# A hybrid decoder layer on 8 cores: x fetched in merged runs, both spreads in front of half b, the first h_hi halved

## The chip, the cores and the metric

The kernel runs on one Trainium2 chip, the same program on all 8 cores, each with its own inputs. The time is that of the slowest core in device microseconds, from launch to end. A core has TensorE (PE, matmuls into PSUM banks), VectorE (DVE), ScalarE (ACT), GpSimd (POOL) and SyncE (SP, which here only issues transfers), and 16 DMA engines that bring data from HBM. They meet through semaphores.

## What is computed

One layer of a decoder at batch 1, 512 tokens and width 1024, in float32. It first forms the modulated, normalised input h, and projects it:

```python
shift, scale, gate = jnp.split(jax.nn.silu(c) @ w_ada + b_ada, 3, axis=-1)
h = rms_norm(x, g_pre) * (1.0 + scale[:, None, :]) + shift[:, None, :]
proj = h @ w_in
...
y = jnp.concatenate([y_fox, y_nsa], axis=-1) @ w_out
return x + gate[:, None, :] * rms_norm(y, g_post)
```

Between the two stand two groups of attention heads (8 with a forget gate, 8 with compressed, selected and windowed keys). `rms_norm` divides each token by the root of its mean square plus 1e-6. The change touches only the way to h.

## The kernel before

Every core computes the keys and values of all 512 tokens, and the queries, gates and output of its own 64. x lies transposed: `xT` is 128 partitions x 8 chunks (`KD`) x 512 tokens, and h is made chunk by chunk as `h_hi` plus a remainder `h_lo`, so that a product takes three matmuls (hi by hi, hi by lo, lo by hi). Weights are split in the same way (`w_hi` on ScalarE, `w_lo` on GpSimd). In HBM each row of `in_xT` holds the 512 tokens and behind them the core's own 64 once more (`XW` = 576 columns).

The start, in order:

- SP issues five transfers of x (`XPARTS`: chunks 0-1, 2-3, 4-5, 6, 7; line 293), and then the units of `UNITS` into the 11 slots of `raw` (line 299): per chunk two units "ada" of 512 KB (the two halves of w_ada for that chunk) and one "w6" of 384 KB (columns of w_in for six products). A slot is filled again once its unit has been released. The own tokens' columns `x_own` come in a transfer of their own behind ("w6", 4) (line 303, 1024 runs of 256 B), small tables (`kon`, `cs`, `csq`) behind ("w6", 5), and `wng`, `w2k`, `w2v`, `bf` behind ("w6", 6).
- ScalarE squares the even chunks (line 380), VectorE the odd ones (line 564), TensorE sums them over partitions (line 936). VectorE takes the variances out (line 574), GpSimd raises them to -0.5 in two instructions, for tokens 0-255 and 256-511 (line 336). TensorE spreads the four columns of roots over `RSTD_BANK` (`spread_roots`, line 896).
- For each chunk c, `ada(c)` multiplies silu(c) by the two ada units (`ada_half`, line 905; called half a and half b below), VectorE copies the result (`ada_copy`, line 569), `columns` transposes it (line 924), and VectorE makes `shift` and `amul` from it (lines 586-590).
- VectorE multiplies chunk 0 of `xT` by `RSTD_BANK` (line 604). ScalarE makes `h_hi` of it with `shift` and `amul` (line 393), VectorE `h32` (line 596) and `h_lo` (line 599).
- TensorE then runs the six products of each chunk: for chunks 0 and 1 in the lines 983, 987 and 992, with the next `ada` between them, from chunk 2 on by `mm3` (lines 881-883).

In front of the first product TensorE does this:

```python
pe.wait_ge(silc_done, 1)
ada_half(0, 0)
pe.wait_ge(root_done, 1)
spread_roots(range(2))
ada_half(0, 1).then_inc(ada_ready, 1)
pe.wait_ge(root_done, 2)
spread_roots(range(2, NT)).then_inc(rstd_ready, 1)
columns(0)
keep_awake(4)
```

`keep_awake(n)` is n matmuls on data that nobody reads. VectorE's order there is `ada_copy(0)`, then the wait for `rstd_ready` and the multiplication of chunk 0, then `modulation(0)` and `cut_h(0)`. The first product waits for `hi_done` (w_hi of its weights) and `h_hi_done`.

Of the kernel before, what the change touches and what calls it, by code (L numbers as in the profile page):

```python
# [24 lines left out]
P = 128  # L25
# [74 lines left out]
def core_program(nc, d):  # L100

    with ExitStack() as ctx:
# [66 lines left out]
        with ExitStack() as early:  # L169
            xT = sb("xT", [P, KD, SEQ], F32, early)  # L170
            rstd = sb("rstd", [P, SEQ], F32, early)
            own_sq = sb("own_sq", [P, OWN], F32, early)
            ada_sb = sb("ada_sb", [P, 2 * P], F32, early)
            ada_col = sb("ada_col", [P, 2], F32, early)
            var = sb("var", [P, NT + 1], F32, early)
            rstd_col = sb("rstd_col", [P, NT + 1], F32, early)
            ident32 = sb("ident32", [P, 32], F32, early)
            with ExitStack() as stats:

                sq_even = sb("sq_even", [P, 2, SEQ], F32, stats)  # L180
                sq_odd = sb("sq_odd", [P, 2, SEQ], F32, stats)
            x_own = sb("x_own", [P, KD, OWN], F32, early)
            h32 = sb("h32", [P, SEQ], F32, early)
# [17 lines left out]
        with ExitStack() as ffs:  # L201
# [5 lines left out]
        raw_landed = [sem(f"raw_landed{i}") for i in range(NRAW)]  # L207
        cols_in, kon_in, cs_in, small_in, mask_in, rows_in, xres_in, ng_in, xo_in = (sem(n) for n in (
            "cols_in", "kon_in", "cs_in", "small_in", "mask_in", "rows_in", "xres_in", "ng_in", "xo_in"))
        x_in = [sem(f"x_in{i}") for i in range(len(XPARTS))]  # L210
# [80 lines left out]
        def _(sp):  # L291
            for i, (k0, k1) in enumerate(XPARTS):
                sp.dma_start(xT[:, k0:k1, :], d["xT"][:, k0:k1, 0:SEQ]).then_inc(x_in[i], 16)  # L293
            for n, u in enumerate(UNITS):
# [4 lines left out]
                sp.dma_start(raw[:, n % NRAW, 0:w], d[kind][i]).then_inc(raw_landed[n % NRAW], 16)  # L299
                if u == ("w6", 4):  # L300

                    sp.wait_ge(var_done, NT)
                    sp.dma_start(x_own[:, :, :], d["xT"][:, :, SEQ:XW]).then_inc(xo_in, 16)
                if u == ("w6", 5):
                    sp.dma_start(kon[:, P:K_END], d["consts"][:, P:K_END]).then_inc(kon_in, 16)
                    sp.dma_start(cs[:, :, :], d["rope_k"]).then_inc(cs_in, 16)
                    sp.dma_start(csq[:, :, :], d["rope_q"]).then_inc(cs_in, 16)
                if u == ("w6", 6):
                    sp.dma_start(wng[:, :, :], d["w_ng"]).then_inc(ng_in, 16)
# [61 lines left out]
        def _(act):  # L371
# [4 lines left out]
            for j in range(KD // 2):  # L376
                act.wait_ge(x_in[XPIECE[2 * j]], 16)
                if j >= 2:
                    act.wait_ge(sq_summed, 2 * j - 3)
                act.activation(sq_even[:, j % 2, :], xT[:, 2 * j, :], ACT.Square).then_inc(even_done, 1)  # L380

# [7 lines left out]
            for c in range(KD):  # L389
                high(c)  # L390
                act.wait_ge(xn_done, c + 1)
                act.wait_ge(mod_done, 2 * c + 2)
                act.activation(h_hi[:, c, :], xT[:, c, :], ACT.Identity, bias=shift[:, c:c + 1], scale=amul[:, c:c + 1])\  # L393
                   .then_inc(h_hi_done, 1)
                if c == 0:
                    act.activation(rstd[:, :], RSTD_BANK[:, :], ACT.Copy).then_inc(rstd_done, 1)
                if c == 5:
                    act.wait_ge(xo_in, 16)
                    act.activation(sq_odd[:, 0, :].rearrange("p (k t) -> p k t", k=KD), x_own[:, :, :], ACT.Square)\
                       .then_inc(osq_own, 1)  # L400
# [143 lines left out]
        def _(dve):  # L544
# [14 lines left out]
            for j in range(KD // 2):  # L559
                dve.wait_ge(x_in[XPIECE[2 * j + 1]], 16)  # L560
                if j >= 2:
                    dve.wait_ge(sq_summed, 2 * j - 2)
                x_odd = xT[:, 2 * j + 1, :]
                dve.tensor_tensor(sq_odd[:, j % 2, :], x_odd, x_odd, ALU.mult).then_inc(odd_done, 1)
# [14 lines left out]
            def normalise(c):  # L579
                dve.wait_ge(rstd_done, 1)  # L580
                dve.tensor_tensor(xT[:, c, :], xT[:, c, :], rstd[:, :], ALU.mult).then_inc(xn_done, 1)

# [10 lines left out]
            def cut_h(c):  # L593
                dve.wait_ge(mod_done, 2 * c + 2)
                dve.wait_ge(xn_done, c + 1)
                dve.tensor_scalar(h32[:, :], xT[:, c, :], amul[:, c:c + 1], shift[:, c:c + 1], ALU.mult, ALU.add).then_inc(h32_done, 1)
                dve.wait_ge(h32_done, c + 1)
                dve.wait_ge(h_hi_done, c + 1)
                dve.tensor_tensor(h_lo[:, c, :], h32[:, :], h_hi[:, c, :].bitcast(F32), ALU.subtract).then_inc(h_cut, 1)


            ada_copy(0)
            dve.wait_ge(rstd_ready, 1)
            dve.tensor_tensor(xT[:, 0, :], xT[:, 0, :], RSTD_BANK[:, :], ALU.mult).then_inc(xn_done, 1)
            for c in range(KD):
# [12 lines left out]

            dve.wait_ge(xo_in, 16)
            dve.wait_ge(rstd_ready, 2)  # L620
# [257 lines left out]
        def _(pe):  # L878
# [86 lines left out]
            pe.wait_ge(ident_in, 16)  # L965
            pe.wait_ge(silc_done, 1)
            ada_half(0, 0)
            pe.wait_ge(root_done, 1)
            spread_roots(range(2))
            ada_half(0, 1).then_inc(ada_ready, 1)  # L970
            pe.wait_ge(root_done, 2)
            spread_roots(range(2, NT)).then_inc(rstd_ready, 1)
            columns(0)
            keep_awake(4)


            for c in range(2):
                pe.wait_ge(hi_done, c + 1)
                pe.wait_ge(h_hi_done, c + 1)
                for i in range(6):  # L980
# [494 lines left out]
```

## Time and profile before

| | |
|---|---|
| median of 3 runs | 173.69 us (173.49 to 195.24) |
| the profiled execution | 172.44 us, of which the span of its slowest core, core 6, is 170.4 us |
| spans of the cores | 168.4 to 170.4 us |
| TensorE | 94% of the span busy, 1213 matmuls |
| VectorE, ScalarE, GpSimd | 52%, 38%, 30% |
| bytes moved by DMA | 39.81 MB in 15134 packets |

A span runs from a core's first to its last instruction. The time of an execution also holds the launch, so it is some 2 us more. Times in the views are us from the start of that core's span. Of TensorE's clock the profile prints the granted share of 2.4 GHz: 1.00 is 2.4 GHz, 0.50 is 1.2 GHz.

### The profile page before, as it was taken

What the parts mean: (1) busy time and instruction counts of PE and PEld (TensorE: products, weight loads), DVE (VectorE), ACT (ScalarE), POOL (GpSimd) and SP (SyncE); (2) the same over time, 40 slices, a digit from 0 to 9 for tenths busy, and PEclk for the clock granted to TensorE, in tenths of its full rate; (3) what the DMA queues carried; (4) which work ended last, traced back from release to release, by engine and by line L of the source; (5) the groups of instructions that cost most, each with busy time, mean ns of one, the idle gap of its engine ahead of it and who ended that gap; (6) DMA issues with size and microseconds to landing.
All of it is one profiled execution on the core that took longest, in us unless ns stands there. A gap on an engine that the chain in (4) does not pass through costs nothing.

```text
span 170.4 us, 3135 instructions; the slowest of 8 cores (168.4 to 170.4 us)
## 1 busy us (share of the span) xinstructions
PE 159.8 (94%) x1213; PEld 115.0 (67%) x1213; DVE 88.2 (52%) x188; ACT 64.7 (38%) x129; POOL 51.5 (30%) x44
## 2 busy tenths in 40 slices
PE   6775999999999999999999999999999999999990
PEld 6652766667766775368899887777787866556650
DVE  0332545674466449967950035895883377106312
ACT  3140333333133129725141253459837243145120
POOL 3003444263440503799943060323343000000001
PEclk9999599999999999999999999999999999999996
DMA  4899999999999995799967294034842989995001
GB/s 87 231 300 317 366 307 343 325 291 285 294 332 329 347 340 184 203 274 300 343 230 213 25 347 129 0 125 124 307 147 105 270 268 316 329 323 224 0 0 63
DMA packets 15134, 39.81 MB, mean 234 GB/s; under 512 B 3088, under 2 KB 3600, under 8 KB 15120
## 3 DMA queue, kind: packets, MB, share of 16 engines
q1 hardware_dynamic: 14832, 39.51, 73.1%
q10 hardware_dynamic: 288, 0.11, 0.4%
q8 instruction: 9, 0.15, 0.4%
q14 instruction: 5, 0.04, 0.1%
HBM read 39.35 MB, written 0.26 MB: 232 GB/s over the span
## 4 chain that ended last, share of the span: by engine, by line
PE 63%; issue 22%; DMA 7%; SPq 2%; ACT 1%; DVE 1%; POOL 1%; POOLq 0%; ACTq 0%
PE bank L881 14%; PE bank L883 12%; PE bank L882 12%; DMA raw<-in_ada 7%; PE bank L905 5%; PE bank L1023 4%; PE bank L1072 2%; PE bank L987 2%; PE bank L983 2%; PE bank L1207 2%; SPq L293 2%; PE bank L992 2%; PE bank L1181 2%; PE bank L1226 1%; PE bank L924 1%
## 5 line engine op out<-in xcount | busy, mean ns | idle before, releaser
L343 POOL TENSOR_TENSOR w_lo<-raw,w_hi 128x768 fp32r<-128x768 f32 (+2 forms) x24 | 39.1, 1635 | 51.2 <-ACT w_hi L387 51.1
L881 PE MATMUL bank<-w_hi,h_hi 128*128 128x264 f32 (+1 forms) x64 | 23.0, 359 | 0.0
L881 PE MATMUL bank<-h_hi,w_hi 128*128 128x512 f32 x52 | 21.7, 417 | 0.0
L882 PE MATMUL bank<-w_lo,h_hi 128*128 128x264 f32 (+1 forms) x64 | 21.6, 337 | 0.0
L883 PE MATMUL bank<-w_hi,h_lo 128*128 128x264 f32 (+1 forms) x64 | 21.6, 337 | 0.0
L387 ACT ACTIVATE w_hi<-raw 128x768 fp32r<-128x768 f32 (+2 forms) x24 | 16.5, 696 | 11.9 <-DMA raw<-in_w 7.8
L883 PE MATMUL bank<-h_hi,w_lo 128*128 128x512 f32 x52 | 20.4, 393 | 0.0
L882 PE MATMUL bank<-h_lo,w_hi 128*128 128x512 f32 x52 | 20.4, 392 | 0.0
L1023 PE MATMUL bank<-raw,h_own 128*64 128x512 f32 x64 | 16.0, 607 | 0.0
L393 ACT ACTIVATE h_hi<-xT,shift,amul 128x512 fp32r<-128x512 f32 x8 | 6.5, 816 | 24.7 <-DVE amul L590 24.7
L495 ACT ACTIVATE pT<-bank 128x512 f32<-128x512 f32 x12 | 7.2, 596 | 18.1 <-PE bank L1207 18.1
L881 PEld LDWEIGHTS bank<-w_hi,h_hi 128*128 128x128 f32 x64 | 12.0, 188 | 2.7 <-POOL w_lo L343 1.0
L883 PEld LDWEIGHTS bank<-w_hi,h_lo 128*128 128x128 f32 x64 | 12.0, 188 | 1.3
L882 PEld LDWEIGHTS bank<-w_lo,h_hi 128*128 128x128 f32 x64 | 12.1, 189 | 1.0
L881 PEld LDWEIGHTS bank<-h_hi,w_hi 128*128 128x128 f32 x52 | 9.8, 188 | 3.5 <-issue 2.1
L367 POOL TENSOR_TENSOR rstd_o<-ssq,mhalf 128x1 f32<-128x1 f32 x1 | 0.6, 552 | 36.6 <-DVE ssq L869 36.6
L883 PEld LDWEIGHTS bank<-h_hi,w_lo 128*128 128x128 f32 x52 | 9.8, 188 | 2.2
L931 PE MATMUL bank<-q_bd 128*128 128x128 f32 x44 | 9.3, 384 | 1.6 <-POOL q_bd L329 1.6
L882 PEld LDWEIGHTS bank<-h_lo,w_hi 128*128 128x128 f32 x52 | 9.8, 188 | 1.4
L905 PE MATMUL bank<-raw,silc 128*32 128x256 f32 x128 | 9.1, 396 | 1.7 <-DMA raw<-in_ada 1.7
L770 DVE SCALAR_TENSOR_TENSOR gacc<-raw,silc,gacc 128x1024 f32<-128x1024 f32 x7 | 10.1, 1441 | 0.1
L931 PEld LDWEIGHTS bank<-q_bd 128*128 128x128 f32 x44 | 8.5, 289 | 2.1 <-POOL q_bd L329 1.6
(204 smaller groups left out, 257.4 us busy)
## 6 DMA issues: line engine op xcount, KB each, us to landing
raw<-in_ada SPq DMA_DIRECT2D x16, 512.0 KB, 13.1
raw<-in_wq SPq DMA_DIRECT2D x8, 512.0 KB, 14.7
raw<-in_gate SPq DMA_DIRECT2D x8, 512.0 KB, 3.7
raw<-in_wz SPq DMA_DIRECT2D x8, 512.0 KB, 8.1
raw<-in_wo SPq DMA_DIRECT2D x8, 512.0 KB, 10.0
raw<-in_w SPq DMA_DIRECT2D x8, 384.0 KB, 12.5
raw<-in_w2nd SPq DMA_DIRECT2D x8, 260.0 KB, 8.6
raw<-in_fv SPq DMA_DIRECT2D x8, 256.0 KB, 5.3
```

The lines of the kernel that those rows point to most:

```text
L293: sp.dma_start(xT[:, k0:k1, :], d["xT"][:, k0:k1, 0:SEQ]).then_inc(x_in[i], 16)
L343: pool.tensor_tensor(w_lo[:, s, 0:w], raw[:, UNIT[u] % NRAW, 0:w], w_hi[:, s, 0:w].bitcast(F32), ALU.subtract).then_inc(split_done, 1)
L387: act.activation(w_hi[:, n % NSPLIT, 0:w], raw[:, UNIT[u] % NRAW, 0:w], ACT.Copy).then_inc(hi_done, 1)
L393: act.activation(h_hi[:, c, :], xT[:, c, :], ACT.Identity, bias=shift[:, c:c + 1], scale=amul[:, c:c + 1])\
L495: act.activation(pT[:, s % 2, :], PT_BANK[:, :], ACT.Copy).then_inc(pt_copied, 1)
L770: dve.scalar_tensor_tensor(gacc[:, :], src, silc[:, 0, k:k + 1], gacc[:, :], ALU.mult, ALU.add)\
L881: pe.matmul(dst, l_hi, r_hi, start=start, stop=False)
L882: pe.matmul(dst, l_hi, r_lo, start=False, stop=False)
L883: return pe.matmul(dst, l_lo, r_hi, start=False, stop=stop)
L905: last = pe.matmul(ADA_BANK[32 * j:32 * j + 32, 0:2 * P], silc[:, 0, k:k + 1].to_broadcast([P, 32]), w[:, 256 * j:256 * j + 256], start=(h ...
L931: pe.matmul(AWAKE_BANK[:, 0:P], q_bd[:, 0, :], q_bd[:, 0, :], start=True, stop=True)
L1023: last = pe.matmul(dst[HD * h:HD * h + HD, :], h_own[:, k, :], w[:, 512 * h:512 * h + 512], start=(k == 0), stop=(k == KD - 1))
```

## The change

x comes with its own tokens' columns: each of the five transfers now takes all 576 columns of its chunks, as one run per partition (4608 B for two chunks, 2304 B for one) where it took 2048 B per chunk. The separate transfer of `x_own`, its semaphore and the waits on it are gone. The tables that went behind ("w6", 5) now go behind ("w6", 7), and those behind ("w6", 6) behind ("wq", 0). On TensorE two `keep_awake` matmuls stand ahead of half a, and all four spreads ahead of half b. On VectorE the multiplication of chunk 0 stands ahead of `ada_copy(0)`. The first `h_hi` is halved: ScalarE makes tokens 0-255, VectorE tokens 256-511, and all later waits on `h_hi_done` count one more.

```diff
         with ExitStack() as early:
-            xT = sb("xT", [P, KD, SEQ], F32, early)
+            xT = sb("xT", [P, KD, XW], F32, early)
+            x_own = xT[:, :, SEQ:XW]
...
             for i, (k0, k1) in enumerate(XPARTS):
-                sp.dma_start(xT[:, k0:k1, :], d["xT"][:, k0:k1, 0:SEQ]).then_inc(x_in[i], 16)
+
+                sp.dma_start(xT[:, k0:k1, :].rearrange("p k t -> p (k t)"), d["xT"][:, k0:k1, :].rearrange("p k t -> p (k t)"))\
+                  .then_inc(x_in[i], 16)
...
-                if u == ("w6", 4):
-
-                    sp.wait_ge(var_done, NT)
-                    sp.dma_start(x_own[:, :, :], d["xT"][:, :, SEQ:XW]).then_inc(xo_in, 16)
-                if u == ("w6", 5):
+                if u == ("w6", 7):
                     sp.dma_start(kon[:, P:K_END], d["consts"][:, P:K_END]).then_inc(kon_in, 16)
...
-                if u == ("w6", 6):
+                if u == ("wq", 0):
                     sp.dma_start(wng[:, :, :], d["w_ng"]).then_inc(ng_in, 16)
...
-                act.activation(h_hi[:, c, :], xT[:, c, :], ACT.Identity, bias=shift[:, c:c + 1], scale=amul[:, c:c + 1])\
+
+                n = SEQ // 2 if c == 0 else SEQ
+                act.activation(h_hi[:, c, 0:n], xT[:, c, 0:n], ACT.Identity, bias=shift[:, c:c + 1], scale=amul[:, c:c + 1])\
                    .then_inc(h_hi_done, 1)
...
             def cut_h(c):
                 dve.wait_ge(mod_done, 2 * c + 2)
                 dve.wait_ge(xn_done, c + 1)
-                dve.tensor_scalar(h32[:, :], xT[:, c, :], amul[:, c:c + 1], shift[:, c:c + 1], ALU.mult, ALU.add).then_inc(h32_done, 1)
+                if c == 0:
+                    n = SEQ // 2
+                    dve.scalar_tensor_tensor(h_hi[:, 0, n:SEQ], xT[:, 0, n:SEQ], amul[:, 0:1], shift[:, 0:1].to_broadcast([P, SEQ - n]),
+                                             ALU.mult, ALU.add).then_inc(h_hi_done, 1)
+                dve.tensor_scalar(h32[:, :], xT[:, c, 0:SEQ], amul[:, c:c + 1], shift[:, c:c + 1], ALU.mult, ALU.add).then_inc(h32_done, 1)
                 dve.wait_ge(h32_done, c + 1)
-                dve.wait_ge(h_hi_done, c + 1)
+                dve.wait_ge(h_hi_done, c + 2)
...
+            dve.wait_ge(rstd_ready, 1)
+            dve.tensor_tensor(xT[:, 0, 0:SEQ], xT[:, 0, 0:SEQ], RSTD_BANK[:, :], ALU.mult).then_inc(xn_done, 1)
             ada_copy(0)
-            dve.wait_ge(rstd_ready, 1)
-            dve.tensor_tensor(xT[:, 0, :], xT[:, 0, :], RSTD_BANK[:, :], ALU.mult).then_inc(xn_done, 1)
...
             pe.wait_ge(silc_done, 1)
+            keep_awake(2)
             ada_half(0, 0)
             pe.wait_ge(root_done, 1)
             spread_roots(range(2))
-            ada_half(0, 1).then_inc(ada_ready, 1)
             pe.wait_ge(root_done, 2)
             spread_roots(range(2, NT)).then_inc(rstd_ready, 1)
+            ada_half(0, 1).then_inc(ada_ready, 1)
             columns(0)
             keep_awake(4)
...
                 pe.wait_ge(hi_done, c + 1)
-                pe.wait_ge(h_hi_done, c + 1)
+                pe.wait_ge(h_hi_done, c + 2)
```

Below are the instructions in program order. The line numbers of the changed kernel are its own. On TensorE, between the last square sums and the first product, before the change (`raw,silc` is a half of ada, `kon,rstd_col` the spreads, `q_bd` the matmuls of `keep_awake`):

```order
L936 MATMUL bank<-sq_even,ones 32x128 x4
L936 MATMUL bank<-sq_odd,ones 32x128 x4
L905 MATMUL bank<-raw,silc 32x256 x4
L896 MATMUL bank<-kon,rstd_col 128x128 x2
L905 MATMUL bank<-raw,silc 32x256 x4
L896 MATMUL bank<-kon,rstd_col 128x128 x2
L924 MATMUL bank<-kon,ada_sb 128x128 x2
L931 MATMUL bank<-q_bd 128x128 x4
L983 MATMUL bank<-h_hi,w_hi 128x512 x6
```

and in the changed kernel:

```order
L938 MATMUL bank<-sq_even,ones 32x128 x4
L938 MATMUL bank<-sq_odd,ones 32x128 x4
L933 MATMUL bank<-q_bd 128x128 x2
L907 MATMUL bank<-raw,silc 32x256 x4
L898 MATMUL bank<-kon,rstd_col 128x128 x4
L907 MATMUL bank<-raw,silc 32x256 x4
L926 MATMUL bank<-kon,ada_sb 128x128 x2
L933 MATMUL bank<-q_bd 128x128 x4
L986 MATMUL bank<-h_hi,w_hi 128x512 x6
```

Two matmuls of `keep_awake` now stand ahead of half a, and the second pair of spreads has moved ahead of half b.

On VectorE, from the last of the variances to the normalisation of chunk 1, before the change:

```order
L574 ISA var 128x1
L569 COPY ada_sb<-bank 128x256
L604 TENSOR_TENSOR xT<-xT,bank 128x512
L586 TENSOR_REDUCE ada_col<-bank 128x2
L588 TENSOR_SCALAR shift<-ada_col,vecT 128x1
L590 TENSOR_SCALAR amul<-ada_col,bscale,vecT 128x1
L596 TENSOR_SCALAR h<-xT,amul,shift 128x512
L599 TENSOR_TENSOR h_lo<-h,h_hi 128x512
L581 TENSOR_TENSOR xT<-xT,rstd 128x512
```

and in the changed kernel:

```order
L573 ISA var 128x1
L606 TENSOR_TENSOR xT<-xT,bank 128x512
L568 COPY ada_sb<-bank 128x256
L585 TENSOR_REDUCE ada_col<-bank 128x2
L587 TENSOR_SCALAR shift<-ada_col,vecT 128x1
L589 TENSOR_SCALAR amul<-ada_col,bscale,vecT 128x1
L597 SCALAR_TENSOR_TENSOR h_hi<-xT,amul,shift 128x256
L599 TENSOR_SCALAR h<-xT,amul,shift 128x512
L602 TENSOR_TENSOR h_lo<-h,h_hi 128x512
L580 TENSOR_TENSOR xT<-xT,rstd 128x512
```

The multiplication by the bank now comes ahead of the copy of ada, and one instruction of 256 columns for `h_hi` has come ahead of `h32` (printed as h).

## Rows read from the trace of the kernel before

**Rows 1.** The page: granted TensorE clock, tenths, in 40 slices of 4.26 us.

```profile
PEclk9999599999999999999999999999999999999996
```

**Rows 2.** Spans of cores, and mean granted TensorE clock.

```profile
core 1: 169.6 us, clock 0.990
...
core 4: 170.1 us, clock 0.986
...
core 6: 170.4 us, clock 0.981
```

**Rows 3.** Waits of TensorE over the whole span, core 6 (total, times, longest).

```profile
PE bank L905 <- DMA raw<-in_ada: 1.7, 2, 1.2
...
PE bank L983 <- ACT h_hi L393: 0.4, 1, 0.4
```

**Rows 4.** Busy by stretch, core 6: PE, PEld, DVE, ACT, POOL; PEclk, DMA, GB/s.

```profile
2.00:12.00 10.00, 8.03 (x76) 6.76 (x79) 2.77 (x7) 3.13 (x6) 0.00 (x0) 1.00 0.92 234
12.00:20.00 8.00, 6.01 (x65) 3.79 (x54) 2.39 (x12) 1.39 (x2) 2.44 (x3) 0.83 1.01 338
...
22.00:62.00 40.00, 40.00 (x257) 27.40 (x257) 22.55 (x55) 11.45 (x15) 15.17 (x8) 1.00 0.99 319
```

**Rows 5.** Timeline of core 6: start, us, engine, line, tile, idle before.

```profile
14.43 1.37 POOL L336 TENSOR_TENSOR rstd_col<-var,mhalf 128x2 f32<-128x2 f32 x2 [12.51 <-DVE var L574]
...
17.13 0.95 PE L905 MATMUL bank<-raw,silc 128*32 128x256 f32 x8 [1.21 <-DMA raw<-in_ada]
...
18.00 1.22 PE L896 MATMUL bank<-kon,rstd_col 128*128 128x128 f32 x4
...
18.19 0.42 DVE L569 COPY ada_sb<-bank 128x256 f32<-128x256 f32 x1 [3.69 <-PE bank L905]
...
19.26 0.69 DVE L604 TENSOR_TENSOR xT<-xT,bank 128x512 f32<-128x512 f32 x1 [0.65 <-PE bank L896]
...
20.55 0.81 ACT L393 ACTIVATE h_hi<-xT,shift,amul 128x512 fp32r<-128x512 f32 x1 [1.70 <-DVE amul L590]
...
21.51 1.63 PE L983 MATMUL bank<-h_hi,w_hi 128*128 128x512 f32 x6 [0.39 <-ACT h_hi L393]
```

**Rows 6.** Timeline of core 1, the same columns.

```profile
14.82 1.37 POOL L336 TENSOR_TENSOR rstd_col<-var,mhalf 128x2 f32<-128x2 f32 x2 [12.90 <-DVE var L574]
...
16.53 0.64 PE L905 MATMUL bank<-raw,silc 128*32 128x256 f32 x8 [0.23 <-DMA raw<-in_ada]
...
17.09 0.71 PE L896 MATMUL bank<-kon,rstd_col 128*128 128x128 f32 x4
...
17.30 0.42 DVE L569 COPY ada_sb<-bank 128x256 f32<-128x256 f32 x1 [2.41 <-PE bank L905]
...
17.78 0.44 PE L924 MATMUL bank<-kon,ada_sb 128*128 128x128 f32 x2
...
18.45 0.16 DVE L586 TENSOR_REDUCE ada_col<-bank 128x2 f32<-128x8 f32 x1
...
20.09 1.63 PE L983 MATMUL bank<-h_hi,w_hi 128*128 128x512 f32 x6 [0.98 <-ACT h_hi L393]
```

**Rows 7.** Timeline of core 4, the same columns.

```profile
15.11 0.99 PE L905 MATMUL bank<-raw,silc 128*32 128x256 f32 x8 [2.36 <-DMA raw<-in_ada]
...
21.41 1.60 PE L983 MATMUL bank<-h_hi,w_hi 128*128 128x512 f32 x6 [1.17 <-ACT h_hi L393]
```

**Rows 8.** Groups by shape, core 6: busy, mean ns of one, idle before.

```profile
L387 ACT ACTIVATE w_hi<-raw 128x768 fp32r<-128x768 f32 x8 | 6.7, 835 | 7.8 <-DMA raw<-in_w 7.8
...
L387 ACT ACTIVATE w_hi<-raw 128x520 fp32r<-128x520 f32 x8 | 4.9, 634 | 4.1 <-DMA raw<-in_w2nd 4.0
...
L670 DVE SCALAR_TENSOR_TENSOR q_lo<-bank,q_hi 128x256 fp32r<-128x256 f32 x1 | 0.4, 417 | 0.0
```

**Rows 9.** Who uses the table cs: ns min/median/max, first and last start.

```profile
L643 DVE SCALAR_TENSOR_TENSOR t_swap<-bank,cs x4: 680/686/695, 64.1 to 66.2; 32x512 f32<-32x512 f32 x4
```

**Rows 10.** Timeline of SP, core 6: the issue of the last w6 unit.

```profile
41.37 0.67 SPq L299 DMA_DIRECT2D raw<-in_w  x1
```

More of the change, by code:

```diff
@@ L181, in core_program @@
                 sq_odd = sb("sq_odd", [P, 2, SEQ], F32, stats)
-            x_own = sb("x_own", [P, KD, OWN], F32, early)
             h32 = sb("h32", [P, SEQ], F32, early)
@@ L207, in core_program @@
         raw_landed = [sem(f"raw_landed{i}") for i in range(NRAW)]
-        cols_in, kon_in, cs_in, small_in, mask_in, rows_in, xres_in, ng_in, xo_in = (sem(n) for n in (
-            "cols_in", "kon_in", "cs_in", "small_in", "mask_in", "rows_in", "xres_in", "ng_in", "xo_in"))
+        cols_in, kon_in, cs_in, small_in, mask_in, rows_in, xres_in, ng_in = (sem(n) for n in (
+            "cols_in", "kon_in", "cs_in", "small_in", "mask_in", "rows_in", "xres_in", "ng_in"))
         x_in = [sem(f"x_in{i}") for i in range(len(XPARTS))]
@@ L379, in _ @@
                     act.wait_ge(sq_summed, 2 * j - 3)
-                act.activation(sq_even[:, j % 2, :], xT[:, 2 * j, :], ACT.Square).then_inc(even_done, 1)
+                act.activation(sq_even[:, j % 2, :], xT[:, 2 * j, 0:SEQ], ACT.Square).then_inc(even_done, 1)
             def high(n):
@@ L397, in _ @@
                 if c == 5:
-                    act.wait_ge(xo_in, 16)
                     act.activation(sq_odd[:, 0, :].rearrange("p (k t) -> p k t", k=KD), x_own[:, :, :], ACT.Square)\
@@ L562, in _ @@
                     dve.wait_ge(sq_summed, 2 * j - 2)
-                x_odd = xT[:, 2 * j + 1, :]
+                x_odd = xT[:, 2 * j + 1, 0:SEQ]
                 dve.tensor_tensor(sq_odd[:, j % 2, :], x_odd, x_odd, ALU.mult).then_inc(odd_done, 1)
@@ L580, in normalise @@
                 dve.wait_ge(rstd_done, 1)
-                dve.tensor_tensor(xT[:, c, :], xT[:, c, :], rstd[:, :], ALU.mult).then_inc(xn_done, 1)
+                dve.tensor_tensor(xT[:, c, 0:SEQ], xT[:, c, 0:SEQ], rstd[:, :], ALU.mult).then_inc(xn_done, 1)
             def modulation(c):
@@ L617, in _ @@
                     dve.tensor_scalar(var[0:OWN, NT:NT + 1], OWN_SUM, 1.0 / DM, EPS, ALU.mult, ALU.add).then_inc(var_done, 1)
-            dve.wait_ge(xo_in, 16)
             dve.wait_ge(rstd_ready, 2)
```

## The prediction

> **What bounds the kernel now.** I read the list of TensorE's waits first, as it says where the engine that works 94% of the span stands still. On core 6, the slowest, it waits on a transfer only for the first two halves of ada (1.7 us in two waits, the longest 1.2) and 0.4 us on the first h_hi [rows 3]. The table by stretch confirms it: from 22 to 62 us TensorE is busy for 40.00 of 40.00 us [rows 4]. So after the first product (line 983), TensorE sets the end, and what comes before it is a start-up that counts one for one until some transfer is late.
>
> The change works almost wholly in this start-up, so the next view is the timeline from 12 to 24 us, on three cores, since the time is that of the slowest one. The roots are ready when GpSimd's two instructions end. On core 6 that is 14.43 + 1.37 = 15.80, but half b has to wait for its unit until 17.13, after 1.21 us of idleness. The granted clock then stands at 1.2 GHz (the 5 in the fifth slice, from 17.0 us [rows 1]), half b takes 0.95 us and the second pair of spreads 1.22, where core 1 shows 0.64 and 0.71 [rows 5, 6]. The spreads stand behind half b, though their roots were there 1.3 us before it. The multiplication starts at 19.26, h_hi at 20.55, the first product at 21.51 [rows 5]. Core 1 starts its first product at 20.09, core 4 at 21.41 [rows 6, 7]. The spans are 170.4 (core 6), 170.1 (core 4) and 169.6 us (core 1) [rows 2], so from the first product to the end it is 148.9, 148.7 and 149.5 us: a later start is a later end, nearly one for one.
>
> **The start, step by step.** I take core 1 for the durations, as its clock is full there [rows 6].
>
> Copy of ada to first product: 17.30 to 20.09 is 2.79 us. In it the reduction starts at 18.45, though the transposes end at 17.78 + 0.44 = 18.22: it is behind the multiplication on VectorE. With that moved ahead, 0.23 us go. The halved h_hi: ScalarE's cost per column comes from w_hi at two widths, (835 - 634) ns over 248 columns = 0.81 ns, so 256 columns fewer are 0.21 us off the 0.81 [rows 5, 8]. VectorE's half is a row of the same operation and size, 0.417 us [rows 8], and starts beside ScalarE's, which takes 0.60. It puts 0.42 us ahead of h32 on VectorE, but h_lo waited for h_hi anyway and is wanted only after two blocks of products and an ada; I cost that at nothing, and at most at 0.4 us if that cover were gone. The gain of the halving lies between 0 (if ScalarE's fixed share is all of it) and 0.4; I take 0.2, by the two widths. Together 2.79 - 0.23 - 0.21 = 2.35 us from the copy to the first product.
>
> Core 6: the spreads go into its idle time. The first pair was done before half b; the second can follow at 15.9 and end at 16.6; the multiplication ends at 17.4. Half b still starts at 17.13, and from its start to the copy is 0.77 us on core 1 (16.53 to 17.30): copy at 17.90, first product at 20.25, against 21.51. **Gain 1.26 us**, if the clock is full. If it stays at 1.2 GHz, the copy stays at its 18.19 [rows 5] and the transposes, 0.44 us at full clock, take some 0.2 more: first product at 20.75, gain 0.76. I take the full clock, since 0.7 us of spreads now lie in the 1.21 us of idleness.
>
> Core 4: its half a came late (2.36 us of idleness) and ran in 0.99 us, at the lower clock [rows 7]. Two matmuls of keep_awake, 0.7 us, now cut that idleness. With full clock: half a 15.11 + 0.56, four spreads 4 x 0.345 = 1.38 (17.09 to 17.78 for two on core 1), half b at 17.05, copy at 17.82, first product at 20.17, gain 1.24. At the lower clock the four spreads take twice 1.17 and stand ahead of half b: half a to 16.03, spreads to 18.4, copy at 19.1, first product at 21.5, gain nothing.
>
> Core 1: here half b's unit is there soon after the roots (16.19), and now the second pair stands ahead of half b. It starts at 16.19 + 0.04 + 0.69 = 16.92 instead of 16.53, the copy at 17.69 (the multiplication, from 16.95 to 17.65, is just done), the first product at 20.04. **Gain 0.05 us**: what the halving and the reordering win, the spreads ahead of half b take. Where nothing waits on a transfer, the reordering costs what the rest wins.
>
> **The transfer of x.** It grows by 128 x 8 x 64 x 4 = 262,144 bytes, all ahead of ada. From 2 to 12 us, when x runs in 2048 B runs, the core moves 234 GB/s; from 12 to 20 us, with runs of 4096 and 3072 B, 338 [rows 4]. At the early rate the extra bytes cost 1.1 us, and everything in the start-up is that much later. If the longer runs (4608 and 2304 B) brought the later rate at once, 2.36 MB would take 7.0 us where 2.10 MB took 9.0: 2.0 us earlier. A rate of 263 GB/s, a third of the way between the two, makes it nothing. I take nothing, since part of the early rate is the first bytes' latency, which no run length cures, and keep both ends.
>
> The Trainium skill has a rule on this, in "DMA: Bandwidth & Descriptors", section "Where 436 GB/s comes from": a load from HBM is bound by the HBM side, about 358 GB/s per core. By that rule runs of 2 KB are not what limits x, the longer ones win nothing, and the extra bytes cost 0.73 us, so the forecast would be 173.6. The trace neither reaches that limit from 2 to 12 us (234) nor afterwards (338, 319) [rows 4], so something else holds the early rate down.
>
> **The transfers behind.** x_own's 1024 runs of 256 B leave the stretch before chunk 5, and the tables of some 0.85 MB (by their shapes in the code) move from among the ada units to behind the last of them. At 319 GB/s [rows 4] 1.1 MB are 3.5 us by which the last ada units can come earlier. No wait on TensorE stands there on core 6, so I cost the gain at nothing; it is cover for an earlier start. The tables are issued after the last w6 unit, which SP issued at 41.37 [rows 10]; even 15 us from issue to landing leave them 7 us ahead of the first use of cs at 64.1 [rows 9].
>
> **The sum.** Core 6: 20.25 + 148.9 = 169.2. Core 4: 20.17 + 148.7 = 168.9. Core 1: 20.04 + 149.5 = 169.5, which is now the slowest. So the span goes from 170.4 to 169.6: -0.8 us. The profiled execution took 172.44 us, 2.0 above its span and 1.25 below the median of 173.69; I take the difference off the median: **172.9 us**.
>
> **The rivals.**
> - *x in merged runs comes sooner* (0.15). The early rate speaks for it. Every core then starts up to 2.0 us earlier, but the ada units follow at their own pace, and I allow 1.3: 171.6 to 172.3.
> - *The clock stays low on core 4* (0.2). For it: its half a waits for a transfer, and no change shortens that. The spreads at 1.2 GHz then stand in front of half b; the span is 170.1, the time 173.4.
> - *Slower: x's extra bytes come at the early rate* (0.15). All starts move by 1.1 us: 172.9 + 1.1 = 174.0, with core 4 at the lower clock 174.5. The point from which it decides is 0.8 us, when the last x lands that much later than now; the net is then zero.
> - *The start is gained and lost again* (0.05): TensorE earlier by 1.2 us runs into ada units, as DMA is 0.99 busy from 22 to 62 us [rows 4]. Against it the 3.5 us above. Time 173.7.
> - The forecast, 172.3 to 173.3: 0.45.
>
> **The numbers.** The range takes in the early and the late x: 171.6 to 174.6. A difference of 2% is 3.5 us, about what a measurement of this kernel can tell from no change, and more than any case reaches; I leave 0.02 and 0.03 for what I haven't seen.
>
> **What would show it.** In the profile after: the four spreads end before half b starts on the cores whose half b waits; the granted clock is full at half b on cores 4 and 6; first h_hi takes some 0.6 us and VectorE's part 0.42; copy to first product is 2.35 us; the first product starts at 20.0 to 20.3 on all three cores; x_in's last part lands when it did. It would be wrong if the last x were over 0.8 us later, if half b ran in 0.95 us again, or if TensorE showed waits for ada or for the tables between 22 and 100 us.

## The result and the profile after

The changed kernel took 175.19 us (median of 5 runs, 174.79 to 195.19), the kernel before, on the same chip, 173.92 us (median of 5, 173.49 to 195.24). The ratio is 1.0106, with a 95% interval of 1.0067 to 1.0144: about 1.8 us slower, within 2%, and outside the range that I gave (171.6 to 174.6). The times near 195 us are runs in which a whole die was throttled; the ratio leaves them out.

The profiled execution took 175.19 us. First the clock row of the page and two of the spans (fastest and slowest core):

```profile
PEclk9975999999999999999999999999999999999997
```

```profile
core 3: 171.2 us, clock 0.982
...
core 7: 173.3 us, clock 0.975
```

In [rows 1] one slice is low, the fifth (from 17.0 us). Now the fourth and, in part, the third are low (slices of 4.33 us; by the table below the low stretch of core 7 runs from about 11 to 17.7 us). All eight cores have such a stretch between 8 and 18 us, seven of them for 6.8 us and core 3 for 3.4. Before, four cores (1, 4, 5 and 6) had one of 3.4 us somewhere between 9 and 21 us, and four had none. Even the fastest core, with 171.2 us, is slower than the slowest one before [rows 2].

The table by stretch, core 7, with the columns of [rows 4]:

```profile
2.00:8.00 6.00, 5.63 (x32) 4.95 (x31) 0.00 (x0) 1.67 (x3) 0.00 (x0) 1.00 0.89 229
8.00:11.00 3.00, 0.00 (x0) 0.00 (x0) 1.12 (x5) 0.63 (x1) 0.00 (x0) 0.99 0.98 302
11.00:18.00 7.00, 6.70 (x68) 4.71 (x68) 2.23 (x4) 1.26 (x2) 0.00 (x0) 0.52 1.01 331
...
24.00:68.00 44.00, 44.00 (x274) 30.74 (x274) 25.16 (x59) 14.31 (x21) 15.68 (x9) 1.00 0.94 302
```

The same stretches of the start in the kernel before, core 6:

```profile
2.00:8.00 6.00, 5.46 (x32) 4.90 (x31) 0.90 (x5) 1.79 (x3) 0.00 (x0) 1.00 0.89 205
8.00:11.00 3.00, 2.28 (x32) 1.58 (x32) 1.18 (x2) 0.63 (x1) 0.00 (x0) 1.00 0.99 274
11.00:18.00 7.00, 4.29 (x56) 2.08 (x56) 1.92 (x10) 1.26 (x2) 1.37 (x2) 0.95 0.99 323
```

From 24 us on TensorE is full until 68 us, as it was from 22 us before [rows 4]. Nearly all of the loss lies ahead of that. From 8 to 11 us TensorE did 2.28 us of work before and does none now; VectorE, which did 0.90 us of work ahead of 8 us, does none; and from 11 to 18 us the granted clock is 0.52.

The list of waits, core 7: TensorE's, then VectorE's up to 24 us (total, times, longest).

```profile
PE bank L938 <- DVE sq_odd L563: 3.7, 1, 3.7
...
PE bank L986 <- ACT h_hi L393: 0.6, 1, 0.6
PE bank L1075 <- DVE q_lo L672: 0.5, 1, 0.5
```

```profile
DVE ident L552 <- DMA kon<-in_consts: 9.8, 1, 9.8
DVE sq_even L573 <- PE bank L938: 3.3, 1, 3.3
```

And VectorE's in the kernel before, core 6:

```profile
DVE ident L553 <- DMA kon<-in_consts: 7.0, 1, 7.0
...
DVE sq_odd L564 <- DMA xT<-in_xT: 2.9, 3, 1.5
```

VectorE's first instruction reduces the identity (the first 128 columns of kon), which ScalarE's queue fetches with a small transfer of 64 KB. On these two cores it was there at 7.0 us before and is there at 9.8 now. VectorE's squares of x stand behind this instruction. From the second square on they used to wait for x, and now x is there first. The issue list, for the issues from 1 to 8 us (operation, count, KB each, median us to landing), before:

```profile
q1 hardware_dynamic: 571, 1.11, 66.8%
...
kon<-in_consts ACTq DMA_DIRECT2D x1, 64.0 KB, 5.8
```

and after:

```profile
q1 hardware_dynamic: 316, 1.33, 74.9%
...
kon<-in_consts ACTq DMA_DIRECT2D x1, 64.0 KB, 8.6
```

From issue to landing the same 64 KB take 8.6 us instead of 5.8 (on the mean of the eight cores 8.6 instead of 5.2), while the queue q1, which carries x, moves 1.33 MB in 316 packets instead of 1.11 MB in 571: a packet grew from 1.9 to 4.2 KB. On the eight cores the identity lands at 9.3 to 10.1 us (5.2 to 7.2 before).

Before, on core 6, the squares, their sums and `keep_awake` went like this (from the timeline):

```profile
7.80 0.68 DVE L564 TENSOR_TENSOR sq_odd<-xT 128x512 f32<-128x512 f32 x1
...
8.54 0.42 PE L936 MATMUL bank<-sq_odd,ones 128*32 128x128 f32 x8 [0.60 <-DVE sq_odd L564]
...
8.89 0.71 PE L931 MATMUL bank<-q_bd 128*128 128x128 f32 x4
...
13.47 0.43 PE L936 MATMUL bank<-sq_odd,ones 128*32 128x128 f32 x8
```

What happens now on core 7:

```profile
1.17 0.45 ACTq L371 DMA_DIRECT2D kon<-in_consts  x1
...
6.97 0.66 PE L938 MATMUL bank<-sq_even,ones 128*32 128x128 f32 x8
...
9.81 0.37 DVE L552 TENSOR_REDUCE ident<-kon 128x32 f32<-128x128 f32 x1 [9.81 <-DMA kon<-in_consts]
...
10.56 1.28 DVE L563 TENSOR_TENSOR sq_odd<-xT 128x512 f32<-128x512 f32 x2
...
11.30 0.65 PE L938 MATMUL bank<-sq_odd,ones 128*32 128x128 f32 x8 [3.67 <-DVE sq_odd L563]
...
11.89 1.22 PE L933 MATMUL bank<-q_bd 128*128 128x128 f32 x4
...
13.82 0.63 ACT L378 ACTIVATE sq_even<-xT 128x512 f32<-128x512 f32 x1 [1.81 <-PE bank L938]
...
17.80 0.39 PE L938 MATMUL bank<-sq_odd,ones 128*32 128x128 f32 x8
...
18.73 1.37 POOL L334 TENSOR_TENSOR rstd_col<-var,mhalf 128x2 f32<-128x2 f32 x2 [16.81 <-DVE var L573]
...
20.79 0.64 PE L907 MATMUL bank<-raw,silc 128*32 128x256 f32 x8
20.97 0.69 DVE L606 TENSOR_TENSOR xT<-xT,bank 128x512 f32<-128x512 f32 x1 [2.17 <-PE bank L898]
...
21.57 0.42 DVE L568 COPY ada_sb<-bank 128x256 f32<-128x256 f32 x1
...
23.16 0.48 DVE L597 SCALAR_TENSOR_TENSOR h_hi<-xT,amul,shift 128x256 fp32r<-128x256 f32 x1
23.22 0.60 ACT L393 ACTIVATE h_hi<-xT,shift,amul 128x256 fp32r<-128x256 f32 x1 [4.22 <-DVE amul L589]
...
23.96 0.47 PE L986 MATMUL bank<-h_hi,w_hi 128*128 128x512 f32 x1 [0.58 <-ACT h_hi L393]
```

The first sum of squares (L938) was done at 7.6 us. Then TensorE stands idle for 3.67 us, until the first odd square, and when it starts again its clock has fallen: a sum takes 0.65 us, where the last one takes 0.39, and a keep_awake(2), four matmuls in the trace (L933), takes 1.22, where core 6 before and kernel 5 below show 0.71 at full clock. A chunk pair needs two sums and one keep_awake, and each square waits for a buffer that a sum frees (ScalarE's at 13.82 waited 1.81 us for L938, no longer for x). So from 11 to 18 us TensorE itself sets the pace, at 1.2 GHz. The chain that ended last says the same (start, us, what; its longest pieces up to 16 us):

```profile
1.17 8.61 DMA kon<-in_consts
11.96 1.15 PE bank L933 x4
13.11 1.01 PE bank L938 x16
14.12 1.16 PE bank L933 x4
```

The last sum ends at 18.2 us (13.9 on core 6 before), the roots at 20.10 (15.80, from [rows 5]), the first product is at 23.96 (21.51). From there to the end it is 173.3 - 23.96 = 149.3 us, against 148.7 to 149.5 on the three cores before.

### The profile page after: what moved, and what is told of

The parts are those of the page before. It is cut to its first block, busy times and chain, and to the rows that moved or that the text cites. A ratio compares the mean times of both kernels' runs of the same rounds, so it can differ in the third digit from the quotient of the medians.

```text
span 173.3 us, 3142 instructions; the slowest of 8 cores (171.2 to 173.3 us)
## 1 busy us (share of the span) xinstructions
PE 161.7 (93%) x1217; PEld 116.1 (67%) x1217; DVE 87.2 (50%) x189; ACT 64.1 (37%) x129; POOL 51.0 (29%) x44
## 2 busy tenths in 40 slices
DMA packets 13710, 39.81 MB, mean 230 GB/s; under 512 B 2048, under 2 KB 2560, under 8 KB 13696
## 4 chain that ended last, share of the span: by engine, by line
PE 58%; issue 22%; DMA 11%; DVE 3%; ACT 2%; POOL 1%; POOLq 0%; ACTq 0%; DVEq 0%
PE bank L883 12%; PE bank L885 10%; PE bank L884 10%; DMA raw<-in_w2nd 6%; DMA kon<-in_consts 5%; PE bank L907 4%; PE bank L1075 2%; PE bank L1026 2%; PE bank L938 2%; PE bank L933 2%; PE bank L990 2%; PE bank L986 2%; PE bank L1210 2%; PE bank L995 2%; PE bank L1184 2%
## 5 line engine op out<-in xcount | busy, mean ns | idle before, releaser
L393 ACT ACTIVATE h_hi<-xT,shift,amul 128x512 fp32r<-128x512 f32 (+1 forms) x8 | 6.3, 792 | 29.7 <-DVE amul L589 29.7
L933 PE MATMUL bank<-q_bd 128*128 128x128 f32 x48 | 10.9, 400 | 1.6 <-POOL q_bd L327 1.6
L933 PEld LDWEIGHTS bank<-q_bd 128*128 128x128 f32 x48 | 9.5, 294 | 2.9 <-POOL q_bd L327 1.6
L772 DVE SCALAR_TENSOR_TENSOR gacc<-raw,silc,gacc 128x1024 f32<-128x1024 f32 x7 | 10.1, 1439 | 0.1
```

What stands on the lines that cost most here:

```text
L393: act.activation(h_hi[:, c, 0:n], xT[:, c, 0:n], ACT.Identity, bias=shift[:, c:c + 1], scale=amul[:, c:c + 1])\
L772: dve.scalar_tensor_tensor(gacc[:, :], src, silc[:, 0, k:k + 1], gacc[:, :], ALU.mult, ALU.add)\
L933: pe.matmul(AWAKE_BANK[:, 0:P], q_bd[:, 0, :], q_bd[:, 0, :], start=True, stop=True)
```

## The experiments

Kernels 1 to 4 ran on one chip (before: 172.13 us), 5 to 8 on a second (173.33), 9 to 12 on a third (173.03). Each ratio is to the kernel before on the same chip, with its 95% interval; the changed kernel's is 1.0106. Expectations that are given in us, those of kernels 1 to 4, are on the scale of the first chip, where the kernel before took 173.92 us: what counts for them is the ratio times 173.92, not the time on the other chip.

**1. The squares in front of the wait.** Theory A: the identity comes late and VectorE's squares stand behind it. Theory B (the rival of my prediction): x itself comes later. In the changed kernel VectorE's seven first instructions go behind its four squares (a part of the edit; the dots stand for lines left out):

```
+            for j in range(KD // 2):
+                dve.wait_ge(x_in[XPIECE[2 * j + 1]], 16)
...
+                dve.tensor_tensor(sq_odd[:, j % 2, :], x_odd, x_odd, ALU.mult).then_inc(odd_done, 1)
+
             dve.wait_ge(ident_in, 16)
```

> The changed kernel, with VectorE's seven first instructions (identity, silu of c) put behind its four squares of x, so that the squares no longer wait for the transfer of the identity. Theory A (the long runs of x hold back the two small transfers on ScalarE's queue; VectorE's squares, TensorE and its clock follow): VectorE's first square at 7 to 7.5 us instead of 10.6 on core 7, roots 2 us earlier, time 172.6 to 173.6 against 175.2. Rival B (x itself lands later, since its transfer grew): no more than 0.3 us are won, 174.9 or more. Rival C (four spreads ahead of half b cost the time): 175 as well.

Measured: 172.94 us, ratio 1.0044 (0.9995 to 1.0093), which is 174.7 us on the first chip's scale: below B's 174.9 and C's 175, but not down to A's 172.6 to 173.6. VectorE waits for x again and for nothing else at its start (waits of VectorE to 24 us, core 0):

```profile
DVE sq_odd L556 <- DMA xT<-in_xT: 11.8, 4, 6.6
```

By the ratios over half of the loss is gone, though the two intervals overlap. The trace says more: GpSimd's roots start at 13.8 to 15.9 us on the eight cores, where the changed kernel has 17.2 to 18.8. But not all of that is kept: cores 1, 5 and 7 have spans of 168.2 to 168.7 us, and cores 0, 2 and 6 still 170.4 to 171.8. These three fell to the low clock at 14 to 25 us, across the spreads and half b, in a new place.

**2. Only the fetch of x undone,** and **3. only the fetch of x changed.** The second kernel is the changed one with x as before and x_own by itself, the third is the kernel before with the merged fetch alone. The line on which both turn, as kernel 2 changes it (kernel 3 makes the opposite edit in the kernel before):

```
-                sp.dma_start(xT[:, k0:k1, :].rearrange("p k t -> p (k t)"), d["xT"][:, k0:k1, :].rearrange("p k t -> p (k t)"))\
-                  .then_inc(x_in[i], 16)
+                sp.dma_start(xT[:, k0:k1, 0:SEQ], d["xT"][:, k0:k1, 0:SEQ]).then_inc(x_in[i], 16)
```

> The changed kernel with x fetched as before (runs of 2048 B, the own tokens' columns in their own transfer behind w6 of chunk 4); everything else of the change stays. Theories A and B: the identity lands at 5.6 to 7.2 us again, and the time is that of the kernel before or less, 172.8 to 173.7. Rival C: it stays at 174.8 to 175.3.

> The kernel before with only the fetch of x changed (merged runs with the own tokens' columns, the separate transfer gone). Theories A and B: as slow as the changed kernel or slower, 175.0 to 176.0, with the identity at 9 to 10 us. Rival C: within 0.5 us of the kernel before.

Measured: the ratio is 1.0001 (0.9972 to 1.0030) for kernel 2 and 1.0138 (1.0083 to 1.0192, four executions) for kernel 3. Both go against C. The waits of VectorE, first kernel 2 (core 3), then kernel 3 (core 4):

```profile
DVE ident L555 <- DMA kon<-in_consts: 7.4, 1, 7.4
```

```profile
DVE ident L549 <- DMA kon<-in_consts: 9.8, 1, 9.8
```

The whole loss sits in the fetch of x. And the rest of the change, from which I expected 0.8 us, gives nothing that shows: the interval of kernel 2 is 0.5 us either way.

**4. The same bytes, shorter runs.** xT's rows in SBUF are 16 columns wider, so that no two runs merge and x comes in runs of 2304 B throughout:

```
-            xT = sb("xT", [P, KD, XW], F32, early)
+            xT = sb("xT", [P, KD, XW + 16], F32, early)
```

> The changed kernel with the same bytes of x, but runs of 2304 B throughout: the rows of the tile in SBUF are 16 columns wider, so that the runs of two chunks don't merge. Theory A: the identity lands at 6 to 8 us instead of 9.3 to 10, and 1 to 2 us are won, 173.2 to 174.3. Rival B, by which the bytes count: no change, 175.0 to 175.4.

Measured: 1.0112 (1.0073 to 1.0151). The expectation of A, that half the length brings back 1 to 2 us, missed. The issues from 1 to 8 us, core 6, one of the later cores:

```profile
q1 hardware_dynamic: 611, 1.34, 79.2%
...
kon<-in_consts ACTq DMA_DIRECT2D x1, 64.0 KB, 8.1
```

The identity lands at 7.6 to 9.7 us, 8.6 on the mean of the cores, where it is 9.7 with runs of 4608 B and 6.4 before: a third of the way back, of which the time shows nothing. This left open whether it is the length or the amount, and kernels 8 and 9 take it up.

**5. TensorE kept busy in the gap.** Eight matmuls on zeros (16 in the trace) behind the first even sum of the changed kernel:

```
                 square_sums(sq_even[:, j % 2, :], j == 0, False).then_inc(sq_summed, 1)
+                if j == 0:
+                    keep_awake(8)
```

> The changed kernel with eight more matmuls of keep_awake behind the first even sums, where TensorE waits for VectorE's first odd square. The identity stays late. If TensorE's clock (1.2 GHz from 10.3 to 17.8 us, with the sums and keep_awake in a chain with the squares) makes most of the loss, the roots come 1.5 to 2 us earlier and the ratio to the kernel before is 0.998 to 1.004. If the late identity alone makes it, the ratio stays at 1.009 to 1.012.

Measured: 1.0029 (0.9996 to 1.0061). The identity still lands at 9.3 to 10.5 us. On core 0 (timeline) the gap is 1.58 us, and the clock stays at 2.4 GHz:

```profile
11.08 0.43 PE L938 MATMUL bank<-sq_odd,ones 128*32 128x128 f32 x8 [1.58 <-DVE sq_odd L563]
11.44 0.71 PE L933 MATMUL bank<-q_bd 128*128 128x128 f32 x4
```

Compare the 0.65 and 1.22 of the changed kernel. With the lateness left and most of the clock given back (no low stretch at the start on three cores, one of 3.4 us on five, about as before the change), the roots start 1.7 us earlier on the mean of the cores and 0.8 of the 1.1 per cent is gone. The lateness with the clock mostly back costs some 0.3 per cent, in an interval that also holds zero. It doesn't follow that the low clock would cost the rest by itself: see kernel 6.

**6. The small transfers first.** Both are issued by SP ahead of x:

```
         def _(sp):
+            sp.dma_start(vecT[:, :], d["vec_cols"]).then_inc(cols_in, 16)
+            sp.dma_start(ident, d["consts"][:, 0:P]).then_inc(ident_in, 16)
...
-            act.dma_start(vecT[:, :], d["vec_cols"]).then_inc(cols_in, 16)
-            act.dma_start(ident, d["consts"][:, 0:P]).then_inc(ident_in, 16)
```

> The changed kernel with the two small transfers (vectors and identity) issued by SP in front of x, so that they can't be held back; x starts 0.9 us later. Theory A (held-back constants): the identity lands before 5 us, VectorE begins with the first x, ratio to the kernel before 0.998 to 1.005. Theory B (the bytes of x): ratio 1.012 or more, since x is another 0.9 us later.

Measured: 0.9997 (0.9976 to 1.0018). Core 0, issues from 1 to 8 us:

```profile
kon<-in_consts SPq DMA_DIRECT2D x1, 64.0 KB, 3.4
```

The identity lands at 3.2 to 4.8 us and the loss is gone, with all of x's merged runs in place and with the last x at 14.0 us on the mean of the cores, 1.6 us later than before the change. It is gone although the clock is not back. Two of the spans:

```profile
core 6: 169.9 us, clock 0.997
core 7: 171.1 us, clock 0.974
```

Seven of the eight cores are at 1.2 GHz at some time between 8 and 18 us, four of them for 3.4 us and three for 6.8. The roots still start at 16.1 us on the mean (18.3 in the changed kernel), since the squares begin with x and not some 4 us behind it. So a low clock at this place costs nothing measurable by itself. By kernels 5 and 6 the loss takes both: squares that begin late, and the sums behind them at half the clock.

**7. x as before, and the squares in front.** Kernel 2 with the edit of kernel 1:

> The changed kernel with x fetched as before, and with VectorE's squares ahead of its seven first instructions. With x as before the identity lands only some 0.3 us behind the first x, so little is to be had: ratio 0.995 to 1.000. If the prologue on VectorE costs more than that even before the change, below 0.995.

Measured: 0.9982 (0.9937 to 1.0028). With x in short runs the order of VectorE's first instructions is worth nothing that can be measured; its identity landed at 4.9 to 7.8 us, 5.1 us after issue on the mean of the cores.

**8. Short runs of x, its own columns right behind it.** x in 2048 B runs; x_own, 1024 runs of 256 B, ahead of the first ada:

```
+                sp.dma_start(xT[:, k0:k1, 0:SEQ], d["xT"][:, k0:k1, 0:SEQ]).then_inc(x_in[i], 16)
+            sp.dma_start(x_own, d["xT"][:, :, SEQ:XW]).then_inc(xo_in, 16)
```

> The changed kernel with x in runs of 2048 B, and the own tokens' columns (1024 runs of 256 B) right behind x, ahead of all weights: the bytes of the change in front of ada without its long runs. Theory A: the identity lands as before, and only ada is some 0.7 to 1.2 us later, ratio 1.001 to 1.006. Theory B (the bytes make the loss): ratio 1.009 or more.

Measured: 1.0053 (1.0017 to 1.0090), as A expected. But the identity lands at 5.9 to 7.6 us on six cores only, and at 8.0 and 9.9 on two (7.4 on the mean, 6.4 before). Here the amount in flight is the changed kernel's and the runs are short: part of the cores show the lateness, so the amount has a share in it, and the first ada lands at 15.5 us on the mean instead of 14.3. The slowest core is one of the two (spans):

```profile
core 1: 172.9 us, clock 0.967
```

**9. Long runs and no more bytes.** x laid out in HBM without its own columns, so that a pair of chunks is one run of 4096 B; x_own comes late and by itself, as before the change, but from a tensor of its own. Against kernel 2:

```
-                sp.dma_start(xT[:, k0:k1, 0:SEQ], d["xT"][:, k0:k1, 0:SEQ]).then_inc(x_in[i], 16)
+                sp.dma_start(xT[:, k0:k1, :], d["xT"][:, k0:k1, :]).then_inc(x_in[i], 16)
...
-                    sp.dma_start(x_own, d["xT"][:, :, SEQ:XW]).then_inc(xo_in, 16)
+                    sp.dma_start(x_own[:, :, :], d["xown"]).then_inc(xo_in, 16)
...
-        m["xT"] = cont(np.concatenate([xT, xT[:, :, own]], 2))
+        m["xT"] = cont(xT)
+        m["xown"] = cont(xT[:, :, own])
```

> The kernel of e2 (x and the own columns apart, as before), with x laid out in HBM without the own columns, so that the transfers of two chunks run in 4096 B instead of 2048 B: the long runs alone, with no more bytes in front of ada. Theory A (run length holds back the small transfers): the identity lands at 8.5 us or later, VectorE begins late, ratio 1.007 or more. Theory B2 (it takes the extra bytes or runs of 2304 B and their multiples; e4 had short runs and was slow): identity at 5 to 7.5 us, ratio 0.996 to 1.002.

Measured: 1.0113 (1.0061 to 1.0164, from two executions of 174.16 and 175.50 us), all of the loss, with not one byte more ahead of ada. Issues from 1 to 8 us, and the clock, core 1:

```profile
q1 hardware_dynamic: 289, 1.10, 79.7%
...
kon<-in_consts ACTq DMA_DIRECT2D x1, 64.0 KB, 8.3
```

```profile
PEclk9975999999999999999999999999999999999998
```

Beside kernel 2 (562 packets and 1.10 MB in the same stretch on its core 3, identity in 6.1 us) what differs up to the first product is the layout of x in HBM and with it the length of the runs. On the mean of the cores the identity takes 7.9 us against 5.2. The extra bytes aren't needed: the longer runs make the identity late and the kernel slow.

**10 and 11. The clock held, with either fetch.** To kernel 7 (10) and kernel 1 (11): keep_awake(4) behind the first even sum, and 6 instead of 4 ahead of the first product.

> The kernel of e7 (x as before, squares first) with four matmuls of keep_awake behind the first even sums and six instead of four ahead of the first product. If the low clock is what makes the slow cores slow, no core shows 1.2 GHz between 8 and 24 us, the slowest span falls by 1 to 2 us, ratio 0.988 to 0.995. If DMA's stragglers make them, the ratio stays at 0.996 to 1.000.

> The same two additions on the kernel of e1 (x in merged runs, squares first). If the clock and the late identity are all that the merged fetch costs, ratio 0.993 to 1.000; if the bytes ahead of ada cost besides, 1.001 to 1.005, and e10 is faster by that much.

Measured: 0.9990 (0.9962 to 1.0019) and 1.0003 (0.9966 to 1.0040). Kernel 11 keeps the merged runs and all of their bytes and is level with the kernel before, between its two expectations; its ten executions lie between 172.16 and 175.13 us. With the squares ahead of the identity and the clock mostly held (three cores have 3.4 us of the low one), the merged fetch costs nothing that the time of the slowest core can tell. The mean of all cores' spans tells it from kernel 10: 170.1 us against 169.5, about half a microsecond. Kernel 10 misses its expectation (0.988 to 0.995): low clock was left on one core only, and it wins nothing. So the low clock isn't what holds back the kernel with x as before.

**12. The reordering undone too.** Kernel 2 with TensorE's and VectorE's order of before; of the change only the halved h_hi and the later tables are left:

```
             spread_roots(range(2))
+            ada_half(0, 1).then_inc(ada_ready, 1)
             pe.wait_ge(root_done, 2)
             spread_roots(range(2, NT)).then_inc(rstd_ready, 1)
-            ada_half(0, 1).then_inc(ada_ready, 1)
```

> The kernel of e2 with the order of TensorE and VectorE as before (two spreads behind half b, the copy ahead of the multiplication, no keep_awake ahead of half a); only the halved h_hi and the later tables are left of the change. By my step for a core whose half b is there in time, the order gives and takes the same: within 0.2% of e2. Rival C (the spreads ahead of half b cost): 0.3% or more below e2.

Measured: 0.9995 (0.9964 to 1.0025). Kernel 2 has 1.0001 on another chip; with intervals of 0.3% either way the two can't be told apart.

## Why the prediction was wrong, point by point

- **The failed step** is "The transfer of x", where I took nothing between the bounds +1.1 and -2.0 us. I costed it by when x lands, and never asked what else is in flight and who waits for it. The identity was in flight on the other queue; its waiter is VectorE's first instruction, with the squares behind it; and TensorE, left idle for 3.67 us, went on at 1.2 GHz. The term stood at 0; the whole change cost 1.8 us by the ratio, and the fetch alone 1.4%, 2.4 us (kernel 3). The row that would have warned was in the trace of before, but not among those that I read: VectorE waiting 7.0 us for kon, with the odd square at 7.80 right behind it.
- **The slower rival** had its condition and its size at x, but not at the end. The last x lands at 13.5 us on the mean of the eight cores, where it landed at 12.4: 1.15 us later, my upper bound of 1.1 and past the deciding point of 0.8. The rate between 2 and 8 us, mean of the cores, is 222 GB/s after and 223 before; the longer runs brought no faster x at all, and the gain that I set against the bytes doesn't exist. I had read 234 against 338 GB/s as the work of the runs' length, and the kernel before contradicts it: with runs of 2048 B throughout, its rate rose from 205 to 274 GB/s between the first two stretches above. The lateness of x is hidden here: at 14 us the chain of squares is held by TensorE at 1.2 GHz. Kernel 6 has its x later still and kernel 11 carries the same bytes, and both are level with the kernel before (kernel 11 to 0.4%, 0.7 us), while kernel 9 has the whole cost without the bytes. So the 174.0 to 174.5 of this rival came nearest to the time, by a cause that decided little.
- **The rule by which I got 173.6**: the limit of about 358 GB/s for loads from HBM, in the Trainium skill's "DMA: Bandwidth & Descriptors", section "Where 436 GB/s comes from". The start-up stays at 222 GB/s, far below it, and the loss in kernel 9, without extra bytes, isn't one that this rule would give.
- **Core 6, gain 1.26 us**: didn't come true. The clock is full at half b (0.64 us, on core 6 as on core 7), as I said, and the spreads end before the multiplication, but the roots are ready at 20.01 instead of 15.80, and core 6 starts its first product at 23.87, 2.36 us later instead of 1.26 earlier. Nor does it show with x as before: kernel 2 (reordered) and kernel 12 (not) can't be told apart.
- **Core 1, gain 0.05 us**: kernels 2 and 12 agree with it for the whole kernel, as far as 0.4% can tell. Where the roots are what all wait for, the spreads ahead of half b take what the halving and the moved multiplication win. After the change every core is such a core: none of the eight shows a wait of TensorE for ada.
- **Copy to first product**: predicted 2.35 us, measured 23.96 - 21.57 = 2.39. ScalarE's half took 0.60 as predicted, VectorE's 0.48 instead of 0.42. As these 0.4 us stand behind a chain that is 4.3 us longer, they can't be seen in the time.
- **After the first product TensorE sets the end**: held. 149.3 us against 148.7 to 149.5, no wait on ada in the list, 44.00 of 44.00 us busy. It isn't one for one below some 20 us, though: before the change, cores 0, 2 and 7 began at 18.2 to 18.9 us and needed 149.6 to 150.6 from there. So 2.45 us at the first product and 0.4 behind it are the 2.9 us between the two slowest cores. The 0.4 is about the wait of 0.5 us on q_lo at L1075, which core 7 alone shows; the chain leads it back to a unit `in_w2nd`, for which ScalarE waited 5.7 us there (3.1 to 4.5 on the other cores, 2.2 to 4.2 before). The profiles differ by more than the ratio's 1.8 us, as the profiled execution of the kernel before was 1.25 us below its median.
- **The tables and x_own**: held, as far as it shows. The tables land at 49 to 55 us, cs ahead of its first use at 66.5, and no wait on them stands in the list. Whether they had a part in the late unit of core 7 isn't shown.
- **Core 4 stays at the lower clock** (0.2, 173.4): the clock was low, but earlier, on every core, and behind another wait (for the odd square, not for ada).

How the loss is made up, kernels 5 and 6 say: 1.1% with a late identity and a clock low for 6.8 us; 0.3%, perhaps nothing, with the identity late and the clock about as before the change; nothing with the identity early and the clock low on seven cores. It is the two together, and no share of it can be given to either alone. How much of the 3.67 us of idleness and how much of the half clock a single core pays isn't separated by these runs.

Why the identity is late is shown as far as this (from issue to landing, on the mean of the eight cores, with lowest and highest):

| kernel | runs of x | ahead of ada | identity, us |
|---|---|---|---|
| before | 2048 B | x | 5.2 (4.0 to 6.0) |
| 2 | 2048 B | x | 5.2 (3.7 to 6.1) |
| 8 | 2048 B, then 256 B | x and own columns | 6.2 (4.7 to 8.7) |
| 4 | 2304 B | x and own columns | 7.4 (6.4 to 8.5) |
| 9 | 4096 and 2048 B | x | 7.9 (6.8 to 8.3) |
| changed | 4608 and 2304 B | x and own columns | 8.6 (8.1 to 8.9) |
| 6 | 4608 and 2304 B, behind the identity | x and own columns | 3.2 (2.0 to 3.6) |

Longer runs alone make it 2.7 us later (9 against 2), more bytes in short runs 1.0 (8 against before), and with the same bytes it grows with the length of the runs (8, 4, changed). A fitting rule is in the Trainium skill's "DMA: Bandwidth & Descriptors", section "Queues, rings and completion order": each DMA engine takes turns between the queues that have work for it, a packet of several descriptors at a time. By it a longer run makes a longer turn for q1, and the 64 KB on q10 get their turns less often; the trace's packets (single runs) of 4.2 KB with 8.6 us, against 1.9 KB with 5.2 us, agree. How large a turn is, no trace here shows, so the rule isn't tested by these runs. They show the step from 2048 to 2304 B (1.2 us, 8 against 4) as large as the one from there to 4608 B (1.2), which is more than the lengths alone suggest; the short pieces in kernel 8 may have a part in that. This stays open; no run tried other lengths.

## What to carry to other kernels

When a transfer is made larger or its runs longer, ask what else is in flight on the same engines at that time, and who waits for that. A small constant on another queue came 3 us later here, and that cost more than the large transfer's own delay. Where an in-order engine begins with such a constant, issue it ahead of the bulk (kernel 6 took back the whole loss), or put the work that doesn't need it in front (kernel 1 took back somewhat over half). And price an idle stretch of TensorE not by its length alone but with what the work behind it takes at half the clock, where that work is what all others wait for: kernels 6 and 10 show that low or full clock can make no difference to the time.

## What was not expected of the hardware

- A 64 KB transfer on q10 took 8.6 us from issue to landing on the mean of the cores beside runs of 4608 B on q1, 7.9 beside 4096 B, 7.4 beside 2304 B and 5.2 beside 2048 B; issued first on q1 itself, 3.2. The longer runs moved x no faster (222 against 223 GB/s from 2 to 8 us).
- TensorE waited 2.8 to 4.1 us for the first odd square on the eight cores of the changed kernel, and each had 3.4 to 6.8 us at 1.2 GHz between 8 and 18 us, with the engine 6.70 of 7.00 us busy on core 7. With 16 matmuls in the same gap (1.58 us of it left idle on core 0) three cores kept 2.4 GHz and five had 3.4 us at 1.2. Low stretches of 3.4 us also stand on four cores of the kernel before, without such a gap.
- Two runs that lie end to end in HBM and in SBUF go out as one by themselves: kernel 9's two chunks of 2048 B per partition, with nothing between them, went out as 289 packets for 1.10 MB, where kernel 2 had 562.
